# Two dense projections in seven block products, with their operand and product sums on VectorE

## The chip, the core and the metric

The program runs on one core of a Trainium2 chip. A core has TensorE (matmuls into the eight PSUM banks; PE in the rows, PEld its weight loads), VectorE (DVE), ScalarE (ACT), GpSimd (POOL) and SyncE (SP, here the queue that issues the weight loads). Each runs its own instruction stream and they meet by semaphores. The metric is the device time of one execution in microseconds; of the kernel before there are three runs, 2044.44, 2048.15 and 2048.47, median 2048.15.

## The reference, cut to what matters

The model is two blocks on 512 rows of 1024 columns, in float32. The first block mixes by attention, projects and feeds forward; the second block, two layers with mixtures of experts, follows and isn't touched by the change:

```
h = h + mix @ w_out                                  # mix 512 x 1024, w_out 1024 x 1024
hn = rms_norm(h, norm2_g)
h = h + (silu(hn @ w_gate) * (hn @ w_up)) @ w_down   # hidden 512 x 2816, w_down 2816 x 1024
x = rms_norm(h, norm_f_g)
... second_block(x, ...)
```

The change is about the two lines that add to h: the product with w_out (the out projection) and the one with w_down (the down projection).

## The kernel before

The kernel is a list of stages. All engines work through it in order, and after each stage all four of TensorE, VectorE, ScalarE and GpSimd meet at one semaphore (`meet`; `stage_done` counts 4 a stage). Inside a stage they go as far as their semaphores let them.

Activations stand transposed in SBUF, 128 of the contracted dimension on the partitions: `HT` holds the mix and later the normed rows, `hidT` (in tile T) the hidden layer, 22 chunks of 128. The stationary operand of a matmul is a 128 x 128 piece of these (one chunk, one tile of 128 rows), the moving one a 128 x 512 piece of a weight matrix, and the result a tile product of 128 x 512 in one PSUM bank. One such call in the code is two MATMUL records in the trace. The residual h is in `X`, four row tiles of 1024 columns.

Weights go through a ring of six slots of 1 MB (`Ring`, tile `wide`). SyncE issues the loads in the order of planning, and waits with load n until TensorE has counted `weights_used` up to n - 5, that is, has released the slot. `HT` lies behind the ring in the same tile `wide`.

`Linear` is a projection. It goes through the 1024 columns in two blocks of 512. The first block goes chunk group by chunk group over the four row tiles (L329, or L315 for the part begun early), the second, `last_block` (L358), tile by tile, so that each row tile's norm can begin while the next tile's matmuls run. VectorE takes each bank by one add onto X (L3429). When a row tile is complete, its norm follows: ScalarE squares the row and takes the root (L502, L504; L626, L628), VectorE takes the reciprocal and scales the row (L509, L511; L641, L643), TensorE transposes two tiles at a time in a `turn` (16 instructions, L533), and ScalarE and VectorE copy the result to HT (L547, L549, L551).

Out projection: 8 chunks x 4 tiles x 2 blocks = 64 calls. Twelve of them, the first slot for three tiles, are issued by `begin` (L315) from the attention stage ahead of it. The turn of tiles 0 and 1 stands behind the matmuls of tile 2. After the last tile TensorE begins the next stage's first matmuls (`between`, L3081), which hide the last tile's norm.

Gate/up stage: 22 pairs of gate and up products, TensorE's L3081; beside them VectorE sums the second block's modulation rows (L1187), whose weights GpSimd loads.

Down projection: 22 x 4 x 2 = 176 calls. Its norm is double (`RowAndTileNorm`): the row is scaled for the block's output and stored, and normed again for the next block, together with two context tiles that are loaded at the stage's start. The context tiles' turn stands behind tile 1, the one of tiles 0 and 1 behind tile 2. At the end the next stage's first matmuls (L1646, L1679) hide the last tile's norm.

Of the kernel before, what the change touches and what calls it, by code (L numbers as in the profile page):

```python
# [178 lines left out]
class Stage:  # L179
# [5 lines left out]
    def tensor(self, pe):  # L185
        pass
# [40 lines left out]
class Ring:  # L227
    def __init__(self, k):
        self.k, self.loads, self.next = k, [], 0
        self.landed_at, self.count = [], [0] * SLOTS  # L230
        self.early, self.behind = set(), {}
# [18 lines left out]
    def fill(self, sp):  # L250
        sp.wait_ge(self.k.x_landed_in[ST - 2], 16)
        for n, parts in enumerate(self.loads):
            if parts is None:
                continue
            if isinstance(parts, ExpertLoads):
                parts.fill(sp)
                continue
            if n in self.early:
                continue
            if n >= SLOTS:  # L260
                sp.wait_ge(self.k.weights_used, n - SLOTS + 1)
            if n in self.behind:
                self.behind[n].await_first_rows(sp)
            self.load(sp, n)

# [18 lines left out]
class Linear(Stage):  # L284


    def __init__(self, k, lhs, nk, w, width, tiles, take, owners=None, rows=P, norm=None):
# [10 lines left out]
        self.norm = norm(done) if callable(norm) else norm and TileNorm(k, norm, done, 0 if n == 8 else 4, inside=True)  # L298
        self.stores = callable(norm)
        self.begun, self.between, self.after = 0, None, None  # L300

    def gpsimd(self, pool, ch):
        if self.stores:
            self.norm.gpsimd(pool)

    def begin(self, pe, tiles):
# [78 lines left out]
    def scalar(self, act, ch):  # L385
        self._take(act, "act", ch)
        if self.norm:
            self.norm.scalar(act, ch)

# [211 lines left out]
class RowAndTileNorm:  # L601
# [58 lines left out]
    def gpsimd(self, pool):  # L660
# [41 lines left out]
class PairAttention(Stage):  # L702
# [108 lines left out]
    def tensor(self, pe):  # L811
# [71 lines left out]
        if self.then:  # L883
# [3 lines left out]
            self.then.begin(pe, 3)  # L887
# [672 lines left out]
class EvenIn(Stage):  # L1560
# [89 lines left out]
    def begin(self, pe, norm, projection):  # L1650
# [4 lines left out]
        projection.banks.taken(pe, len(projection.banks.owners) - 2)  # L1655
# [1475 lines left out]
def two_blocks(nc, A, C, out, scratch):  # L3131
    ctx = ExitStack()
    with ctx:
# [175 lines left out]
        k.both_done = tally("both_done")  # L3309
        k.mods_ready = sem("mods_ready")  # L3310
# [119 lines left out]
        projection.early.then = Linear(k, hT, DK, A["w_out"][0], D, seq, residual, ["dve"] * 8, norm=[(seq, gain(1), None)])  # L3430
# [11 lines left out]
        def mod_sets(l, w, both):  # L3442
# [5 lines left out]
            def gcol(r):  # L3448
# [7 lines left out]
        shrink = Linear(k, lambda c, t: hidT[:, c, t * P:(t + 1) * P], FFN // P, A["w_down"][0], D, seq, residual,  # L3456
                        ["dve"] * 8, norm=lambda done: RowAndTileNorm(
                            k, mod_sets(0, 0, True)[::-1], rowgain, rows, done, (k.small_landed, start.base + 32),
                            away, [(evenrope, C["rope"])]))
# [211 lines left out]
```

## Time and profile before

| | us |
|---|---|
| median of three runs | 2048.15 (2044.44 to 2048.47) |
| profiled execution, span from first to last instruction | 2041.3 |
| its own time outside the span | not given apart |
| out projection, first matmul to the next stage's first | 320.60 to 378.76 |
| gate/up stage | to 703.5 |
| down projection | 703.55 to 859.22 |

The span comes from one execution taken by the hardware profiler; the runs were timed apart from it. Times in rows are in us from the span's start. A row of a timeline gives start, length, engine, line, operation, the tiles written and read, and how many instructions it merges; in brackets is how long the engine was idle before, and whose work ended that. DVEq, ACTq and POOLq are the engines' sequencers, where the meeting of a stage is seen. A row of a stretch gives its length, busy us and count of PE, PEld, DVE, ACT and POOL, then the granted TensorE clock as a share of 2.4 GHz (0.50 is 1.2 GHz), the DMA engines' share and GB/s.

### The profile page before, as it was taken

How to read it: one execution, taken by the hardware profiler on the slowest of the kernel's cores; microseconds unless marked ns; L12 is line 12 of the kernel's file. 1: busy time of each engine (PE TensorE's matmuls, PEld its weight loads, DVE VectorE, ACT ScalarE, POOL GpSimd, SP SyncE). 2: the span in 40 equal slices, each digit the busy share in tenths (PEclk: the TensorE clock that was granted, in tenths of full speed). 3: DMA queues.
4: the chain of work that ended last, by engine and by line, in shares of the span. 5: the costliest groups of instructions: out<-in, count | busy, mean ns of one | idle time of the engine just before them, and what ended most of it. 6: DMA issues, size and time to landing. Idle time of an engine off the chain costs nothing.

```text
span 2041.3 us, 28960 instructions
## 1 busy us (share of the span) xinstructions
PE 1919.5 (94%) x11010; PEld 1050.4 (51%) x11010; DVE 1113.7 (55%) x1860; ACT 643.1 (32%) x1274; POOL 250.0 (12%) x260
## 2 busy tenths in 40 slices
PE   7999999999999999999999999899997999999993
PEld 4544875544444444555655774543335578645330
DVE  2001772387787401257773652667765757457774
ACT  2011661200000000242222650346652656323551
POOL 3000110011111100002200001611102000041101
PEclk9999999999999999999999999999998989999997
DMA  8633101477666421410210102679967020039995
GB/s 264 160 83 124 54 12 42 144 247 260 224 240 245 147 101 41 131 40 12 83 42 1 63 2 84 243 313 340 357 257 260 1 83 2 35 130 371 380 418 197
DMA packets 105559, 318.11 MB, mean 156 GB/s; under 512 B 8967, under 2 KB 42919, under 8 KB 86992
## 3 DMA queue, kind: packets, MB, share of 16 engines
q1 hardware_dynamic: 75008, 184.79, 25.2%
q0 software_dynamic: 25168, 112.53, 15.5%
q10 hardware_dynamic: 5248, 18.94, 2.3%
q8 instruction: 90, 1.47, 0.3%
q14 instruction: 45, 0.37, 0.1%
HBM read 285.72 MB, written 35.76 MB: 157 GB/s over the span
## 4 chain that ended last, share of the span: by engine, by line
PE 74%; issue 8%; DVE 6%; DMA 5%; PEld 5%; PEldq 1%; ACT 1%; POOL 1%; DVEq 0%; ACTq 0%; POOLq 0%; SPq 0%
PE ps L3081 15%; PE ps L2512 7%; PE ps L358 7%; PE ps L1703 6%; PE ps L329 6%; PE ps L833 5%; PE ps L879 4%; PE ps L2882 4%; PE ps L854 4%; PE ps L2533 3%; PE ps L1679 2%; DMA X<-moe_rows,row_token 2%; PEld ps L1426 2%; PE ps L1426 1%; PE ps L2504 1%
## 5 line engine op out<-in xcount | busy, mean ns | idle before, releaser
L3081 PE MATMUL ps<-wide 128*128 128x512 f32 (+1 forms) x736 | 306.5, 575 | 1.9 <-issue 1.7
L3081 PEld LDWEIGHTS ps<-wide 128*128 128x128 f32 x736 | 138.3, 190 | 166.2 <-issue 164.1
L2512 PE MATMUL ps<-wide,X 128*32 x448 | 199.2, 598 | 2.1 <-DVE X L2683 2.1
L2512 PE MATMUL ps<-Z,X 128*32 128x512 f32 x1344 | 199.6, 598 | 0.0
L1703 PE MATMUL ps<-wide 128*128 128x512 f32 (+1 forms) x384 | 148.9, 544 | 0.5 <-issue 0.5
L1187 DVE SCALAR_TENSOR_TENSOR Z<-Z,wide 128x2048 f32<-128x2048 f32 x56 | 131.6, 2350 | 2.8
L833 PE MATMUL ps<-T 64*128 64x256 f32 (+1 forms) x888 | 109.7, 377 | 8.7 <-DVE nm L972 6.8
L1426 PE MATMUL ps<-wide 128*128 128x512 f32 x256 | 113.8, 602 | 2.1 <-issue 1.0
L2512 PEld LDWEIGHTS ps<-wide,X 128*32 128x32 f32 x448 | 47.2, 110 | 125.4 <-issue 125.4
L393 ACT ACTIVATE T<-ps 128x512 f32<-128x512 f32 (+2 forms) x139 | 70.8, 537 | 129.3 <-PE ps L1426 111.5
L904 ACT ACTIVATE T<-T,nm 128x768 f32<-128x768 f32 (+3 forms) x112 | 86.7, 775 | 77.3 <-DVE nm L972 77.3
L1703 PEld LDWEIGHTS ps<-wide 128*128 128x128 f32 x384 | 72.1, 191 | 69.0 <-issue 65.6
L3116 ACT ACTIVATE Z<-ps 128x512 f32<-128x512 f32 x22 | 13.1, 597 | 289.7 <-PE ps L3081 289.7
L3429 DVE TENSOR_TENSOR X<-ps,X 128x512 f32<-128x512 f32 x16 | 11.1, 691 | 171.1 <-PE ps L329 98.5
L2533 PE MATMUL ps<-T,gw 128*32 x328 | 100.7, 592 | 2.3 <-DVE X L2690 1.4
L833 PEld LDWEIGHTS ps<-T 64*128 64x128 f32 x888 | 86.2, 192 | 30.2 <-issue 14.0
L395 DVE COPY T<-ps 128x512 f32<-128x512 f32 (+2 forms) x113 | 69.6, 636 | 58.5 <-PE ps L1426 47.8
L879 PE MATMUL ps<-T,Z 128*64 128x128 f32 x1504 | 98.9, 278 | 0.4 <-ACT wide L920 0.4
L358 PE MATMUL ps<-wide 128*128 128x512 f32 x224 | 97.6, 593 | 0.3
L2533 PE MATMUL ps<-X,gw 128*32 128x512 f32 x208 | 93.5, 592 | 0.0
L2533 PE MATMUL ps<-wide,gw 128*32 128x512 f32 x208 | 93.5, 592 | 0.0
L502 ACT ACTIVATE T<-X 128x1024 f32<-128x1024 f32 x24 | 25.3, 1056 | 199.3 <-DVEq L3470 128.9
(408 smaller groups left out, 3380.9 us busy)
## 6 DMA issues: line engine op xcount, KB each, us to landing
wide<-in_experts SPq DMA_DIRECT2D x64, 1024.0 KB, 9.5
Z<-in_mod_w POOLq DMA_DIRECT2D x32, 1024.0 KB, 5.3
T<-in_experts SPq DMA_DIRECT2D x32, 1024.0 KB, 11.5
X<-in_mod_w POOLq DMA_DIRECT2D x16, 1024.0 KB, 5.5
moe_out<-X ACTq DMA_DIRECT2D x28, 512.0 KB, 8.4
wide<-in_w_gate SPq DMA_DIRECT2D x22, 512.0 KB, 5.4
wide<-in_w_up SPq DMA_DIRECT2D x22, 512.0 KB, 6.5
wide<-in_w_in SPq DMA_DIRECT2D x10, 1024.0 KB, 10.4
```

What stands on the lines that cost most here:

```text
L329: last = pe.matmul(self.banks.bank(u0 + i)[0:self.rows, 0:cn], self.lhs(k0 + c, t), w[:, c, :], start=(k0 + c == 0), stop=(k0 + c == self. ...
L358: last = pe.matmul(self.banks.bank(u0 + i)[:, 0:cn], self.lhs(k0 + c, t), w[:, c, :], start=(k0 + c == 0), stop=(k0 + c == self.nk - 1))
L833: last = pe.matmul(self.S(i, h)[:, at:at + m], q, keys, start=True, stop=True)
L854: last = pe.transpose(self.t.bank(c)[:, b * P:(b + 1) * P], src, k.ident[:, :])
L879: last = pe.matmul(k.ps[64 * h:64 * h + 64, 7, t * P:(t + 1) * P], u["values"][b](h), self.PT[:, j % 2, h, b * P:(b + 1) * P], start=(b * ...
L904: last = act.activation(p, p, ACT.Exp, scale=-1.0, bias=k.nm[:, pi % 2, c:c + 1], accum_out=k.den[:, pi % 2, c:c + 1])
L1187: ins = dve.scalar_tensor_tensor(acc, w, by, acc, ALU.mult, ALU.add)
L1426: last = pe.matmul(self.banks.bank(u), w, k.HT[:, c, 0:SEQ], start=(c == 0), stop=(c == DK - 1))
L1703: last = pe.matmul(self.lin.bank(u)[:, 0:cn], k.HT[:, c, t * P:(t + 1) * P], w[:, c % 4, :], start=(c == 0), stop=(c == DK - 1))
L2512: last = pe.matmul(ps[rows, t % 2, :], mo.xT[:, c, rows], w_rows, start=(c == 0), stop=(c == DK - 1))
L2533: last = pe.matmul(ps[rows, 5 + hf, :], mo.hidT[:, c, rows], w_rows, start=(c == 0), stop=(c == 1))
L3081: last = pe.matmul(self.gu.bank(u)[:, columns], w, self.rhs(c)[:, columns], start=(c == 0), stop=(c == DK - 1))
```

## The change

Both projections become a stage of a new class, `SevenProducts`. With the contracted dimension, the rows and the columns each cut in two, a block product of 2 x 2 by 2 x 2 needs eight products of halves; the class makes seven, over sums and differences of the operands (the scheme of Strassen in Winograd's form). Rows are cut into tiles 0, 1 (low) and 2, 3 (high); `b11`, `b12`, `b21`, `b22` are the quarters of the weight matrix (first index: half of the contracted dimension, second: columns). Each product is over two row tiles, half of the chunks (4 or 11) and 512 columns.

VectorE makes the sums (`mix`), in place where it can: four of activations, S1 to S4 in the prediction (S1 = high0 + high1, S2 = low0 - high0 in place of high0, S3 = low0 - S1 in place of low0, S4 = low1 - S3 in place of low1), and four of weights (T1 = b12 - b11 in place of b11, T3 = b22 - b12 in place of b12, T2 = b22 - T1 in place of T1, T4 = b21 - T2 in place of b21). A product is two tile products, one a row tile; the fourteen tile products of a stage are numbered 1 to 14 in TensorE's order. TensorE's products, in order, in banks a, d, c, f (two each): low0 b11; low1 b21; S1 T1; S2 T3; then, on top of what the bank holds, S4 b22 in c, S3 T2 in a, high1 T4 in f. VectorE adds a bank to X, and some banks to two or three quarters of X, 18 adds a stage in place of 8 (`add`).

TensorE waits for a sum by `operands_mixed`, and for a bank's add by `products_added` before it goes on in the same bank. The four row tiles are complete with tile products 11 to 14 (the two of a's second product, then of f's). The turns keep their numbers: a turn that stood behind tile 1 stands behind a's second product, one behind tile 2 between f's two tiles.

In the down projection `b11` and `b21` take the ring's six slots. `b12` and `b22` are loaded by two DMAs of 11 x 128 rows each (`load_apart`) into the space of HT and the end of Z, after SyncE has seen all engines leave the gate/up stage. In the out projection all quarters lie in the ring, one slot each. The out projection's `begin` issues the first product (8 calls) ahead of the stage. Ring slots are released in two groups, before the last product and at the end.

```
+class SevenProducts(Stage):
+    WIDTH = 512
+    def __init__(self, k, lhs, nk, w, first_sum, banks, norm, apart=None, begun=0):
...
+        self.pieces = [(c, min(4, self.half - c)) for c in range(0, self.half, 4)]
...
+        self.t1, self.t3, self.t2, self.t4 = 2, 3 + n, 4 + 2 * n, 4 + 3 * n
...
+    def load_apart(self, sp):
+        sp.wait_ge(self.k.stage_done, 4 * self.begun)
+        for i, (to, k0) in enumerate(((self.b12, 0), (self.b22, self.half))):
+            src = self.w[k0 * P:(k0 + self.half) * P, self.WIDTH:2 * self.WIDTH].rearrange("(c p) n -> p c n", p=P)
+            sp.dma_start(to, src).then_inc(self.k.quarter_landed[i].sem, 16)
...
+    def product(self, pe, i, name, left, right, first, ready=None):
+        k, bank = self.k, self.bank(name, i)
+        for piece, (c0, cn) in enumerate(self.pieces):
+            if ready:
+                ready(piece)
+            w = self.right(right, piece)
+            for c in range(cn):
+                last = pe.matmul(bank, left[:, c0 + c, i * P:(i + 1) * P], w[:, c, :], start=(first and c0 + c == 0),
+                                 stop=(c0 + c == self.half - 1), skip_group_check=not first)
+        last.then_inc(k.products_full.sem, 1)
...
+    def tensor(self, pe):
...
+        if not self.started:
+            self.begin(pe)
+        for i in range(2):
+            self.product(pe, i, "d", low[1], "b21", True, lambda piece: k.rg.await_landed(pe, self.b21[piece]))
+        for i in range(2):
+            self.product(pe, i, "c", self.s1, "b11", True, lambda piece: self.await_mixed(pe, self.t1 + piece + 1))
+        self.await_mixed(pe, self.t3 + len(self.pieces))
+        for i in range(2):
+            self.product(pe, i, "f", high[0], "b12", True)
+        self.await_b22(pe)
+        self.await_mixed(pe, self.t2)
+        for i in range(2):
+            self.await_added(pe, 5 + i)
+            self.product(pe, i, "c", low[1], "b22", False)
+        for i in range(2):
+            self.await_added(pe, 1 + i)
+            self.product(pe, i, "a", low[0], "b11", False, lambda piece: self.await_mixed(pe, self.t2 + piece + 1))
+        self.await_mixed(pe, self.t4 + len(self.pieces))
+        pe.drain().then_inc(k.weights_used, len(self.pieces) if self.apart else 3)
+        self.await_added(pe, 10)
+        self.turns(pe, 1)
+        for i in range(2):
+            self.await_added(pe, 7 + i)
+            self.product(pe, i, "f", high[1], "b21", False)
+            self.turns(pe, 2 + i)
+        pe.drain().then_inc(k.weights_used, len(self.pieces))
...
+    def vector(self, dve, ch):
...
+        self.mix(dve, self.s1, high[0], high[1], ALU.add)
+        self.mix(dve, high[0], low[0], high[0], ALU.subtract)
+        self.add(dve, 1, "a", 0, 0, 0)
+        self.add(dve, 2, "a", 1, 1, 0)
+        self.await_b12(dve)
+        for i in pieces:
+            x = self.right("b11", i)
+            self.mix(dve, x, self.right("b12", i), x, ALU.subtract)
...
+        for i in range(2):
+            self.add(dve, 11 + i, "a", i, i, 1)
+            self.add(dve, 11 + i, "a", i, i + 2, 1)
+            self.add(dve, 11 + i, "a", i, i + 2, 0)
+            self.tile_ended(dve, ch, i)
+        for i in range(2):
+            self.add(dve, 13 + i, "f", i, i + 2, 0)
+            self.tile_ended(dve, ch, 2 + i)
+        self.norm.vector(dve, ch)
...
-        projection.early.then = Linear(k, hT, DK, A["w_out"][0], D, seq, residual, ["dve"] * 8, norm=[(seq, gain(1), None)])
+        projection.early.then = SevenProducts(k, k.HT, DK, A["w_out"][0], k.Z[:, 0:D], (0, 2, 4, 6),
+                                              lambda done: TileNorm(k, [(seq, gain(1), None)], done, 0, inside=True))
...
-        shrink = Linear(k, lambda c, t: hidT[:, c, t * P:(t + 1) * P], FFN // P, A["w_down"][0], D, seq, residual,
...
+        shrink = SevenProducts(k, hidT, FFN // P, A["w_down"][0], rows[:, 0:3, :].rearrange("p t n -> p (t n)"), (4, 0, 2, 6),
...
+                               (wide[:, SLOTS * SLOT:SLOTS * SLOT + DK * NT * P], k.Z[:, 7 * D:]), len(stages))
```

TensorE's order in the out projection before. Calls are counted here, and equal ones in a row merged; `ps` is PSUM, `wide` the ring and HT, `ident` the identity of a transpose, L3081 the gate/up stage:

```order
L315 MATMUL ps<-wide 128x512 x12
L329 MATMUL ps<-wide 128x512 x20
L358 MATMUL ps<-wide 128x512 x24
L533 MATMUL ps<-ident,T 128x128 x16
L358 MATMUL ps<-wide 128x512 x8
L3081 MATMUL ps<-wide 128x256 x8
L533 MATMUL ps<-ident,T 128x128 x16
```

And now; L484 is the new products' line, with S1 in Z, and lines of unchanged code have moved by 210:

```order
L484 MATMUL ps<-wide 128x512 x16
L484 MATMUL ps<-wide,Z 128x512 x8
L484 MATMUL ps<-wide 128x512 x28
L743 MATMUL ps<-ident,T 128x128 x16
L484 MATMUL ps<-wide 128x512 x4
L3291 MATMUL ps<-wide 128x256 x8
L743 MATMUL ps<-ident,T 128x128 x16
```

There are 56 calls for 64, and between the first turn and the stage's end stand 4 calls, as against 8.

VectorE's order in the out projection before, from its first add onto X (L3429) to the copies behind the first turn (L551):

```order
L3429 TENSOR_TENSOR X<-ps,X 128x512 x5
L509 RECIPROCAL rstd<-ss 128x1
L511 TENSOR_SCALAR T<-X,rstd 128x1024
L3429 TENSOR_TENSOR X<-ps,X 128x512
L509 RECIPROCAL rstd<-ss 128x1
L511 TENSOR_SCALAR T<-X,rstd 128x1024
L3429 TENSOR_TENSOR X<-ps,X 128x512
L509 RECIPROCAL rstd<-ss 128x1
L511 TENSOR_SCALAR T<-X,rstd 128x1024
L551 TENSOR_SCALAR wide<-ps,gains 128x256 x4
```

And now, of the same place the sums of operands (L577) and the adds (L586) up to tile 1's scaled row; the last seven adds before the first reciprocal are those of products 7 to 10 and three of product 11:

```order
L577 TENSOR_TENSOR wide<-wide 128x4x256
L586 TENSOR_TENSOR X<-ps,X 128x512 x2
L577 TENSOR_TENSOR wide<-wide 128x2048 x2
L586 TENSOR_TENSOR X<-ps,X 128x512 x7
L719 RECIPROCAL rstd<-ss 128x1
L721 TENSOR_SCALAR T<-X,rstd 128x1024
L586 TENSOR_TENSOR X<-ps,X 128x512 x3
L719 RECIPROCAL rstd<-ss 128x1
L721 TENSOR_SCALAR T<-X,rstd 128x1024
```

Three adds stand ahead of tile 0's reciprocal and three between its scaled row and tile 1's reciprocal, where one add stood.

## Rows read from the trace of the kernel before

**Rows 1.** The page: busy us by engine; the chain that ended last, by engine

```profile
PE 1919.5 (94%) x11010; PEld 1050.4 (51%) x11010; DVE 1113.7 (55%) x1860; ACT 643.1 (32%) x1274; POOL 250.0 (12%) x260
...
PE 74%; issue 8%; DVE 6%; DMA 5%; PEld 5%; PEldq 1%; ACT 1%; POOL 1%; DVEq 0%; ACTq 0%; POOLq 0%; SPq 0%
```

**Rows 2.** Stretches (out projection, gate/up stage, down projection): length, busy us by engine, clock

```profile
320.60:378.70 58.10, 57.45 (x146) 25.77 (x144) 10.12 (x19) 7.67 (x15) 1.26 (x1) 1.00 0.16 49
378.70:703.50 324.80, 321.57 (x872) 145.26 (x872) 234.58 (x145) 17.54 (x30) 41.87 (x72) 1.00 0.65 225
703.50:859.20 155.70, 155.09 (x384) 70.13 (x385) 17.52 (x32) 16.36 (x33) 3.63 (x6) 1.00 0.28 96
```

**Rows 3.** TensorE's timeline, down projection: start us, length us, instructions

```profile
703.55 75.80 PE L329 MATMUL ps<-wide,T 128*128 128x512 f32 x176 [0.74 <-DVEq L3559]
779.45 38.03 PE L358 MATMUL ps<-wide,T 128*128 128x512 f32 x88
817.32 1.91 PE L533 MATMUL ps<-ident,Z 128*128 128x128 f32 x16
...
859.22 1.93 PE L1646 MATMUL ps<-wide 128*32 128x256 f32 x32 [0.47 <-issue]
```

**Rows 4.** TensorE's timeline, out projection

```profile
320.60 10.57 PE L315 MATMUL ps<-wide 128*128 128x512 f32 x24
331.40 17.41 PE L329 MATMUL ps<-wide 128*128 128x512 f32 x40 [0.23 <-POOLq L3559]
...
369.61 1.91 PE L533 MATMUL ps<-ident,T 128*128 128x128 f32 x16
371.36 7.03 PE L358 MATMUL ps<-wide 128*128 128x512 f32 x16
378.76 1.53 PE L3081 MATMUL ps<-wide 128*128 128x256 f32 x6 [0.36 <-issue]
```

**Rows 5.** VectorE's instructions by shape: count, busy us, mean ns

```profile
L3009 DVE TENSOR_TENSOR Z<-Z 128x1024 f32<-128x1024 f32 x6 | 7.3, 1218 | 9.8 <-DMA Z<-moe_out,token_rows 9.8
...
L1971 DVE TENSOR_TENSOR T<-T 128x3072 f32<-128x3072 f32 x1 | 3.4, 3357 | 0.0
```

**Rows 6.** VectorE's timeline, out projection (idle before it, and what ended that)

```profile
338.62 0.69 DVE L3429 TENSOR_TENSOR X<-ps,X 128x512 f32<-128x512 f32 x1 [16.51 <-PE ps L329]
...
359.65 0.16 DVE L509 RECIPROCAL rstd<-ss 128x1 f32<-128x1 f32 x1 [2.88 <-ACT ss L504]
359.85 0.75 DVE L511 TENSOR_SCALAR T<-X,rstd 128x1024 f32<-128x1024 f32 x1
362.95 0.69 DVE L3429 TENSOR_TENSOR X<-ps,X 128x512 f32<-128x512 f32 x1 [2.34 <-PE ps L358]
...
365.38 0.75 DVE L511 TENSOR_SCALAR T<-X,rstd 128x1024 f32<-128x1024 f32 x1
```

**Rows 7.** VectorE's timeline, down projection

```profile
817.52 0.69 DVE L3429 TENSOR_TENSOR X<-ps,X 128x512 f32<-128x512 f32 x1 [12.52 <-PE ps L358]
...
823.05 0.75 DVE L511 TENSOR_SCALAR Z<-X,rstd 128x1024 f32<-128x1024 f32 x1
```

**Rows 8.** TensorE's timeline near 990 us

```profile
990.69 2.08 PE L1728 MATMUL ps<-X 64*128 64x128 f32 x16 [2.43 <-DVE X L1955]
```

**Rows 9.** Single microseconds there: busy us by engine, granted clock

```profile
990.00:991.00 1.00, 0.31 (x2) 0.34 (x4) 1.00 (x2) 1.00 (x1) 0.00 (x0) 0.76 0.00 0
...
993.00:994.00 1.00, 1.00 (x3) 0.82 (x3) 1.00 (x2) 0.00 (x0) 1.00 (x1) 0.53 0.00 0
```

**Rows 10.** The down projection's loads: a stretch with its DMA GB/s

```profile
705.00:710.00 5.00, 5.00 (x13) 2.22 (x12) 0.00 (x0) 0.00 (x0) 0.09 (x1) 1.00 1.05 395
```

**Rows 11.** The page, DMA issues: count, KB each, us to landing

```profile
wide<-in_experts SPq DMA_DIRECT2D x64, 1024.0 KB, 9.5
```

**Rows 12.** VectorE beside GpSimd, near 918 us: VectorE's timeline

```profile
918.79 4.82 DVE L1940 TENSOR_TENSOR X<-X,T 128x1536 f32<-128x1536 f32 x1
```

**Rows 13.** GpSimd's timeline there

```profile
918.57 3.41 POOL L2021 TENSOR_TENSOR X<-X,T 128x1536 f32<-128x1536 f32 x1
```

More of the change, by code:

```diff
@@ L230, in __init__ @@
         self.landed_at, self.count = [], [0] * SLOTS
-        self.early, self.behind = set(), {}
+        self.early, self.behind, self.apart = set(), {}, {}
     def plan(self, parts):
@@ L264, in fill @@
             self.load(sp, n)
+            if n in self.apart:
+                self.apart[n].load_apart(sp)
     def load(self, sp, n):
@@ L297, in __init__, with begin @@
         done = lambda eng, i: self.banks.taken(eng, n - len(tiles) + i)
-        self.norm = norm(done) if callable(norm) else norm and TileNorm(k, norm, done, 0 if n == 8 else 4, inside=True)
-        self.stores = callable(norm)
+        self.norm = norm and TileNorm(k, norm, done, 0 if n == 8 else 4, inside=True)
         self.begun, self.between, self.after = 0, None, None
[L302 to L306, printed above, removed]
+    def begin(self, pe, tiles=3):
         self.begun = tiles
@@ L658, in tensor, with gpsimd @@
         self.norm.tensor(pe)
-    def gpsimd(self, pool):
+    def gpsimd(self, pool, ch):
         k = self.k
@@ L886, in tensor @@
                 pe.wait_ge(k.packs_scaled.sem, self.mul + self.before)
-            self.then.begin(pe, 3)
+            self.then.begin(pe)
     def scalar(self, act, ch):
@@ L1654, in begin @@
             norm.norm.pair_taken(pe, p)
-        projection.banks.taken(pe, len(projection.banks.owners) - 2)
+        projection.first_banks_free(pe)
         self.k.rg.await_landed(pe, self.rank_slot)
@@ L3309, in two_blocks @@
         k.both_done = tally("both_done")
+        k.quarter_landed = [tally(f"quarter_landed_{i}") for i in range(2)]
+        k.products_full, k.products_added, k.operands_mixed = tally("products_full"), tally("products_added"), tally("operands_mixed")
         k.mods_ready = sem("mods_ready")
@@ L3455, in two_blocks @@
         rows = k.Z[:, D:7 * D].rearrange("p (t n) -> p t n", n=D)
-        shrink = Linear(k, lambda c, t: hidT[:, c, t * P:(t + 1) * P], FFN // P, A["w_down"][0], D, seq, residual,
-                        ["dve"] * 8, norm=lambda done: RowAndTileNorm(
-                            k, mod_sets(0, 0, True)[::-1], rowgain, rows, done, (k.small_landed, start.base + 32),
-                            away, [(evenrope, C["rope"])]))
+        htflat = wide[:, SLOTS * SLOT:SLOTS * SLOT + DK * NT * P]
+        shrink = SevenProducts(k, hidT, FFN // P, A["w_down"][0], rows[:, 0:3, :].rearrange("p t n -> p (t n)"), (4, 0, 2, 6),
+                               lambda done: RowAndTileNorm(
+                                   k, mod_sets(0, 0, True)[::-1], rowgain, rows, done, (k.small_landed, start.base + 32),
+                                   away, [(evenrope, C["rope"])]),
+                               (wide[:, SLOTS * SLOT:SLOTS * SLOT + DK * NT * P], k.Z[:, 7 * D:]), len(stages))
         add(Together(k, start, shrink))
```

109 lines of the change are left out of this document (added).

## The prediction

> **What bounds the kernel now.** I read the page's first part, then the chain that ended last, then the two stages by stretch, then engine by engine in order of time. TensorE is busy 1919.5 us of a span of 2041.3, and 74% of the chain is its matmuls [rows 1]; matmuls overlap, so I take a stage's pace from the spacing of starts, not from busy time. In the down projection TensorE is busy 155.09 of 155.70 us and VectorE only 17.52; in the out projection 57.45 of 58.10 and 10.12 [rows 2]. So both stages are TensorE's, with an idle VectorE beside it: work taken off TensorE shortens them, and work given to VectorE is free as long as it is ready in time. The gate/up stage between them is TensorE's as well (321.57 of 324.80), and it runs at that pace while VectorE is busy 234.58 us with two-operand work [rows 2]: VectorE reading SBUF does not slow TensorE. A gain in the out projection is therefore passed on, not absorbed.
>
> **Price of one call.** A call with 512 columns is two instructions in the trace (88 calls, 176 records). From 779.45 to 817.32 us there are 88 records: 37.87/88 = 0.430 us each, 0.861 a call [rows 3].
>
> **Down projection.** 8 products x 2 tiles x 11 calls = 176 become 7 x 2 x 11 = 154. 22 x 0.861 = **18.9 us** removed. The drains (one in the middle, one at the end) and the two turns inside are as many as before. What could give this back:
>
> Operand sums. VectorE adds from SBUF at 1218 ns for 1024 elements and 3357 for 3072 [rows 5]: (3357 - 1218)/2048 = 1.044 ns an element, so 2.29 us for 2048, 1.75 for 1536, 3.09 for 2816. Four activation sums (2816) and four weight sums (2048 + 2048 + 1536 = 6.33 us) are 12.4 + 25.3 = 37.7 us; ten more product adds at 0.69 [rows 6] are 6.9. VectorE then has some 62 us of work in 137. Order matters more than the sum. The stage starts at 703.55 [rows 3]; a tile product is 9.47 us. S1 and S2 end by 709.8; tile product 2 ends at 722.5 and two adds are done by 723.5; T1's first piece is ready at 725.8 and TensorE wants it after four tile products, at 741.4: 15.6 us of cover. T3 ends at 739.3 against 760.3. T2 and T4 wait for tile product 6 (760.3) and end near 768 and 774, wanted at 798 and 817. I cost all of it at zero.
>
> Late weights. The right-hand quarters, 11 x 128 x 512 x 4 bytes = 2.88 MB each, can't be loaded until the gate/up stage has ended, since they land where its operands lie. Ahead of the first there are up to 1.84 MB of the lower left quarter and GpSimd's 1.57 MB: 6.29 MB. The stretch 705 to 710 moved 395 GB/s [rows 10]: 15.9 us, so near 719, with the second near 727. T1 needs the first by 739.1. The other bound is a 1024 KB load that took 9.5 us to land, 110 GB/s [rows 11]; it is taken up below. I take the first, which is the same weight matrix at the same place. Cost zero.
>
> Ring slots come free in two steps, three before the last two tile products and three at the end, where they came one by one. The next stage's first three loads thus start earlier, the other three a little later than now; they are wanted only after its first two groups of columns. Zero.
>
> The end. A tile's chain from the start of the last add to its normed row took 817.52 to 823.80 = 6.28 us [rows 7]. With three adds for tiles 0 and 1 it is about 8.1 us, under the 9.47 of a tile product, so VectorE keeps up: the pair of tiles 0 and 1 is normed 17.6 us after tile product 11, and TensorE asks for it 9.47 + 0.4 + 1.75 + 9.47 = 21.1 us after. Behind the last tile product there is one add and the same chain as now. Zero.
>
> **Out projection.** 64 calls become 56: 8 x 0.861 = 6.9 us removed. Here products are short (4 calls, 3.44 us) and the cover thin. The begin ahead of the stage is 8 calls, not 12; it ends at 320.60 + 16 x 0.430 = 327.48, and with the 0.48 us that lay between (331.40 less 320.60 + 24 x 0.430) the stage starts at 327.96 [rows 4]. VectorE: S1, S2 (1.22 each), two adds, T1 (2.29), with 0.04 between (359.65 + 0.16 to 359.85) [rows 6]: T1 at 334.2; TensorE wants it at 334.8. That is 0.6 us of cover; should it fail, the cost is tenths. T3 comes at 337.8 against 341.7, T2 at 345.1 against 355.5.
>
> The new wait is at the first turn, which now stands between the two last tile products. It needs tiles 0 and 1 normed, and their sums end only with tile products 11 and 12, at 327.96 + 9 x 3.44 = 358.9 and 362.4. VectorE starts 0.34 us after a product's last matmul (338.62 against 331.40 + 16 x 0.430) [rows 4, 6]. Three adds end at 361.4; the reciprocal follows 2.88 us after the add (this includes ScalarE's first use of the square root), the scaled row ends 359.85 + 0.75 - 359.65 = 0.95 after that starts: 365.2. VectorE stands in that wait with product 12's adds behind it. They end at 367.4; from an add's end to the row's end it is 365.38 + 0.75 - 363.64 = 2.49 us [rows 6]: 369.9. TensorE has finished its tile product at 362.4 + 0.4 + 3.44 = 366.2 and waits **3.7 us**, with the last tile product queued behind the turn. Then the turn (371.36 - 369.61 = 1.75), 3.44 and 0.5: the next stage's matmuls begin at 375.6 where they began at 378.76 [rows 4]. So 6.9 - 3.7 = **3.2 us** gained.
>
> The wait may cost the clock. Near 990 us TensorE waited 2.43 us [rows 8], and then ran at 1.2 GHz in place of 2.4 from the middle of the microsecond at 990 to that of 993 [rows 9]: 3.4 us, of which half is lost, 1.7. The out projection has 1.00 throughout now [rows 2]. Bounds 0 and 1.7; a wait of 3.7 us is nearer to that row, so I take **1.7**. The Trainium skill ("TensorE: Matmul & The Clock Gate", Why this matters for your kernels) warns of idle gaps between bursts of matmuls for this reason; by it the 1.7 is charged, without it the sum would be 22.1.
>
> **Sum.** 18.9 + 3.2 - 1.7 = 20.4 us off the profiled span: 2020.9. That execution's time is not given apart from its span; the median of the runs, 2048.15, is 6.9 above it. 2048.15 - 20.4 = **2027.8**. With the clock kept, 2026.1; with the runs' own scatter (2044.44 to 2048.47) 2022; with the short covers of the out projection and half of its gain gone, and scatter upward, 2035.
>
> **Rivals.**
> Transfers (slower). If the right-hand quarters land at 110 GB/s, the first comes 57.2 us after 702 and T1's first piece at 761.6 instead of 741.4: 20.2 us; the second lands at 785.6, T3 ends at 791.9 and TensorE wants it at 780.5: 11.4 more. 31.6 - 20.4 = 11.2 us slower, 2059. It decides from a total lateness of 20 us. Against it: 395 GB/s at this very place [rows 10]; the slow row [rows 11] is a median of loads with others in flight.
>
> VectorE slowed. An add of 1536 elements took 4.82 us [rows 12] beside GpSimd's own add [rows 13], where the line above gives 1.75: a factor of 2.7. With it the out projection's T1 comes 7.4 us late and T3 2.5 more, then 0.6, and the down projection's T3 6.2: 16.7 of 20.4 us lost, 2044. Against it: GpSimd has 1.26 and 3.63 us of work in the two stages [rows 2], the first over before the sums start, the second DMA issues. The Trainium skill ("SBUF — State Buffer", Who interferes with whom) says that a VectorE instruction with two SBUF inputs contends with a GpSimd instruction that reads SBUF; every operand sum is of that form, but by that rule too there is nothing here to contend with.
>
> Given back later: a later stage starts by something that doesn't move with TensorE, say a transfer. 2041 or more. Against it: 74% of the chain is TensorE's, 5% DMA [rows 1].
>
> **Chances.** Forecast 0.87 (2022 to 2035). VectorE slowed 0.05, of which 0.03 still ends faster by over 0.2% (4.1 us, about what a measurement can tell from no change). Transfers 0.05, 0.01 of it only partly late. Given back 0.03, 0.02 of it within 0.2%. Faster 0.91, same 0.04, slower 0.05.
>
> **What would show it.** Down projection: 308 records at a spacing of 0.430 us, no wait for operand sums, some 137 us. Out projection: one wait of about 3.7 us before the first turn, released by VectorE's scaled row, and a stretch at 1.2 GHz behind it. The forecast is wrong if TensorE waits for a weight sum or for the right-hand quarters, or if the span shrinks by less than the two stages do.

## The result and the profile after

| | median us | fastest to slowest | runs |
|---|---|---|---|
| before | 2048.28 | 2044.44 to 2048.47 | 4 |
| changed | 2033.99 | 2030.73 to 2035.21 | 4 |

The medians are 14.3 us apart. The ratio of the runs is 0.9937, with a 95% interval of [0.9923, 0.9951], which is 12.9 us less (10.0 to 15.8). The forecast was 2027.8, 20.4 us less. It had the direction, and 2034.0 lies inside its range, but the gain is some two thirds of what was forecast.

The page's first part and the chain by engine, answering to [rows 1]:

```profile
PE 1896.8 (93%) x10950; PEld 1040.3 (51%) x10950; DVE 1178.6 (58%) x1904; ACT 643.4 (32%) x1274; POOL 249.0 (12%) x260
...
PE 66%; DMA 6%; DVE 5%; issue 4%; PEldq 1%; PEld 1%; ACT 1%; POOL 0%; DVEq 0%; POOLq 0%; ACTq 0%; SPq 0%
```

TensorE has 22.7 us less busy time, VectorE 64.9 us more. The four stretches of the changed kernel: the out projection, the gate/up stage, the down projection, and the piece behind it up to the wide products of the next stage (the first three answer to [rows 2]; columns as there: length, busy us and count of TensorE's matmuls, its weight loads, VectorE, ScalarE, GpSimd, then granted clock, DMA share, GB/s):

```profile
319.47:377.62 58.15, 53.74 (x131) 24.80 (x129) 30.34 (x37) 7.84 (x15) 1.26 (x1) 0.94 0.17 54
377.62:702.42 324.80, 321.57 (x873) 145.25 (x873) 234.55 (x145) 17.54 (x30) 41.84 (x72) 1.00 0.64 223
702.42:839.28 136.86, 136.14 (x340) 61.78 (x341) 61.75 (x58) 16.36 (x33) 3.62 (x6) 1.00 0.28 103
839.28:853.89 14.61, 9.48 (x81) 6.41 (x81) 5.93 (x11) 5.43 (x12) 1.07 (x2) 0.85 0.70 234
```

The fourth stretch of the kernel before, by the same view:

```profile
859.22:869.63 10.41, 8.62 (x80) 6.23 (x81) 5.55 (x10) 5.42 (x12) 1.07 (x2) 1.00 0.61 210
```

The down projection went from 155.67 us (start of its first matmul to the start of the next stage's) to 136.86: 18.8 less, with the clock at 1.00 throughout. The gate/up stage is unchanged. The out projection took 58.16 and takes 58.15: its eight fewer calls gave nothing. And the piece behind the down projection, which no call was taken from, went from 10.41 to 14.61. That is where to look.

TensorE's timeline in the out projection, answering to [rows 4] (start, length, instructions, and in brackets the idle time before them and what ended it):

```profile
361.69 3.67 PE L484 MATMUL ps<-wide 128*128 128x512 f32 x8 [0.26 <-issue]
368.89 3.67 PE L743 MATMUL ps<-ident,T 128*128 128x128 f32 x16 [3.53 <-DVE T L721]
372.36 4.89 PE L484 MATMUL ps<-wide 128*128 128x512 f32 x8
377.62 1.75 PE L3291 MATMUL ps<-wide 128*128 128x256 f32 x7 [0.36 <-issue]
```

Then the microseconds from 368.13 to 374.95 alone, by stretch, for the granted clock:

```profile
368.13:374.95 6.82, 6.06 (x20) 4.51 (x21) 3.79 (x8) 3.08 (x7) 0.00 (x0) 0.50 0.65 205
```

TensorE stands still for 3.53 us at the first turn, until VectorE's scaled row T is there (the 3.7 of the forecast). From 368.13 it has a clock of 0.50, 1.2 GHz, for 6.8 us: the turn takes 372.36 - 368.89 = 3.47 us where it took 1.75, and from the start of the last tile product to the next stage's first matmul it is 5.26 us, where it is 3.96 at full clock (375.43 to 379.39 in e6, below). The wait and the clock together are 6.5 of the 6.9 us saved by the eight calls.

TensorE's timeline in the down projection, answering to [rows 3]:

```profile
702.42 38.03 PE L484 MATMUL ps<-wide,T 128*128 128x512 f32 x88 [0.75 <-DVEq L3774]
740.29 19.05 PE L484 MATMUL ps<-wide,Z 128*128 128x512 f32 x44
...
816.24 1.94 PE L743 MATMUL ps<-ident,Z 128*128 128x128 f32 x16 [0.25 <-issue]
...
839.28 1.93 PE L1856 MATMUL ps<-wide 128*32 128x256 f32 x32 [0.47 <-issue]
...
845.19 1.97 PE L743 MATMUL ps<-ident,Z 128*128 128x128 f32 x16 [0.32 <-DVE Z L721]
851.67 1.93 PE L1856 MATMUL ps<-wide 128*32 128x256 f32 x16 [4.51 <-POOLq L3774]
853.89 8.27 PE L1889 MATMUL ps<-wide 128*128 128x512 f32 x16 [0.29 <-issue]
```

No wait stands between 702.42 and 816.24, where every operand sum is wanted. In the last rows TensorE waits 4.51 us, before the matmuls at 851.67, for GpSimd's queue. In the kernel before the same matmuls (L1646) waited 1.18 us, and for ScalarE's:

```profile
868.27 1.07 PE L1646 MATMUL ps<-wide 128*32 128x256 f32 x16 [1.18 <-ACTq L3559]
869.63 7.11 PE L1679 MATMUL ps<-wide 128*128 128x512 f32 x16 [0.29 <-issue]
```

The chain of waits of the changed kernel from 838 to 856 us says what GpSimd's queue was waiting for (start, length, what):

```profile
842.86 0.54 POOL T L877
843.40 7.49 DMA rows_away<-X
...
850.92 0.70 POOLq L3774
```

GpSimd issues a load of the rope table and then, at 843.40, a store of a normed row tile, `rows_away<-X`, and the store lands 7.49 us later. The DMA issues of that stretch, after (839 to 851) and before (862 to 868), with KB each and median us to landing:

```profile
wide<-in_ev_w_in SPq DMA_DIRECT2D x2, 1024.0 KB, 8.8
wide<-in_ev_w_in SPq DMA_DIRECT2D x1, 512.0 KB, 12.2
rows_away<-X POOLq DMA_DIRECT2D x1, 512.0 KB, 7.5
```

```profile
rows_away<-X POOLq DMA_DIRECT2D x1, 512.0 KB, 3.9
```

The store of 512 KB took 3.9 us to land and takes 7.5. Beside it run three loads of the next stage, 2.5 MB, that were not there in the kernel before: its loads had gone out one at a time, and the last of them, 512 KB issued near 858.8 us and 5.1 us under way, was over 0.6 us after the store was issued at 863.34.

### The profile page after: what moved, and what is told of

The parts are those of the page before. It is cut to its first block, busy times and chain, and to the rows that moved or that the text cites. A ratio compares the mean times of both kernels' runs of the same rounds, so it can differ in the third digit from the quotient of the medians.

```text
span 2032.2 us, 28926 instructions
## 1 busy us (share of the span) xinstructions
PE 1896.8 (93%) x10950; PEld 1040.3 (51%) x10950; DVE 1178.6 (58%) x1904; ACT 643.4 (32%) x1274; POOL 249.0 (12%) x260
## 4 chain that ended last, share of the span: by engine, by line
PE 66%; DMA 6%; DVE 5%; issue 4%; PEldq 1%; PEld 1%; ACT 1%; POOL 0%; DVEq 0%; POOLq 0%; ACTq 0%; SPq 0%
PE ps L3291 15%; PE ps L484 8%; PE ps L2722 7%; PE ps L1913 6%; PE ps L3092 4%; PE ps L355 3%; PE ps L1043 3%; DMA X<-moe_rows,row_token 3%; PE ps L1089 3%; PE ps L1064 3%; PE ps L2743 3%; PE ps L326 2%; PE ps L1889 2%; PE ps L2714 1%; PE ps L1275 1%
## 5 line engine op out<-in xcount | busy, mean ns | idle before, releaser
L1636 PE MATMUL ps<-wide 128*128 128x512 f32 x256 | 113.8, 602 | 2.1 <-issue 1.0
L484 PE MATMUL ps<-wide,T 128*128 128x512 f32 x220 | 95.3, 593 | 0.7 <-DVEq L3774 0.7
L1089 PEld LDWEIGHTS ps<-T,Z 128*64 128x64 f32 x1504 | 80.6, 136 | 13.2 <-issue 13.2
```

Of the source, the lines that this page charges most:

```text
L484: last = pe.matmul(bank, left[:, c0 + c, i * P:(i + 1) * P], w[:, c, :], start=(first and c0 + c == 0), stop=(c0 + c == self.half - 1), sk ...
L1089: last = pe.matmul(k.ps[64 * h:64 * h + 64, 7, t * P:(t + 1) * P], u["values"][b](h), self.PT[:, j % 2, h, b * P:(b + 1) * P], start=(b * ...
L1636: last = pe.matmul(self.banks.bank(u), w, k.HT[:, c, 0:SEQ], start=(c == 0), stop=(c == DK - 1))
```

## Experiments

All were timed in five rounds beside the kernel before. "Stage to stage" is read from each kernel's own trace: the out projection from its first matmul to the gate/up stage's, the down projection from its first matmul to the next stage's, the tail from there to that stage's first product of 512 columns. "Low" is how long the clock stood at 0.50 at the out projection's turn and at the tail.

| | ratio to before, 95% | median us | out projection | down projection | tail | low, turn / tail |
|---|---|---|---|---|---|---|
| before | | 2045 to 2048 | 58.16 | 155.67 | 10.41 | 0 / 0 |
| changed | 0.9937 [0.9923, 0.9951] | 2033.99 | 58.15 | 136.86 | 14.61 | 6.8 / 6.8 |
| e8 changed again | 0.9947 [0.9934, 0.9960] | 2034.38 | 56.50 | 136.90 | 14.29 | 3.4 / 6.8 |
| e1 down only | 0.9936 [0.9920, 0.9951] | 2034.00 | 58.16 | 136.90 | 14.93 | 0 / 6.8 |
| e2 out only | 0.9991 [0.9982, 1.0000] | 2044.82 | 56.58 | 155.67 | 10.41 | 3.4 / 0 |
| e3 late release | 0.9916 [0.9903, 0.9930] | 2028.87 | 56.50 | 136.32 | 10.95 | 3.4 / 0 |
| e11 e3 again | 0.9913 [0.9900, 0.9926] | 2028.07 | 56.50 | 136.33 | 10.95 | 3.4 / 0 |
| e4 earlier norm | 0.9928 [0.9915, 0.9941] | 2032.09 | 52.01 | 136.87 | 14.56 | 0 / 3.4 |
| e10 e4 again | 0.9915 [0.9898, 0.9931] | 2026.82 | 52.01 | 136.87 | 14.65 | 0 / 3.4 |
| e6 filler | 0.9924 [0.9910, 0.9938] | 2031.26 | 55.19 | 136.87 | 14.17 | 0 / 3.4 |
| e5 both (e3 and e4) | 0.9905 [0.9893, 0.9918] | 2028.02 | 52.02 | 136.32 | 10.95 | 0 / 0 |
| e9 e5 again | 0.9901 [0.9887, 0.9916] | 2026.20 | 52.01 | 136.32 | 10.96 | 0 / 0 |
| e7 before, late release | 1.0022 [1.0012, 1.0032] | 2049.60 | 58.16 | 155.70 | 14.18 | 0 / 3.4 |

**Each half alone.** e1 puts the out projection back to eight products, e2 the down projection.

```diff
-        projection.early.then = SevenProducts(k, k.HT, DK, A["w_out"][0], k.Z[:, 0:D], (0, 2, 4, 6),
-                                              lambda done: TileNorm(k, [(seq, gain(1), None)], done, 0, inside=True))
+        projection.early.then = Linear(k, hT, DK, A["w_out"][0], D, seq, residual, ["dve"] * 8, norm=[(seq, gain(1), None)])
```

> Seven products in the down projection alone; the out projection is the old one. Theory (the out projection gives nothing: its wait of 3.5 us and a low clock of 6.8 us take back the 6.9 us saved): same time as with both, 2034 within 1.5 us, and the out projection lasts 58.2 us as before. Rival (the out projection gives the forecast 1.5 to 3.2 us and the missing time went elsewhere): 2035.5 to 2037.2.

```diff
-        shrink = SevenProducts(k, hidT, FFN // P, A["w_down"][0], rows[:, 0:3, :].rearrange("p t n -> p (t n)"), (4, 0, 2, 6),
-                               lambda done: RowAndTileNorm(
+        shrink = Linear(k, lambda c, t: hidT[:, c, t * P:(t + 1) * P], FFN // P, A["w_down"][0], D, seq, residual,
+                        ["dve"] * 8, norm=lambda done: RowAndTileNorm(
...
```

> Seven products in the out projection alone; the down projection is the old one, with its ring slots released one by one. Theory: within 1 us of the kernel before (2048.3), with a wait of 3.5 us at the first turn, a low clock of 6.8 us behind it, and no wait for GpSimd at the end of the down projection. Rival: 1.5 to 3.2 us faster than before, 2045 to 2046.8.

The down projection alone has the whole gain, as far as intervals of some 3 us either way can tell: 0.9936 against 0.9937 for the change as a whole. The out projection alone gives 0.9991, whose interval ends at 1.0000. Its trace gives 58.16 - 56.58 = 1.6 us, because the low clock lasted half as long here:

```profile
371.47 3.35 PE L751 MATMUL ps<-ident,T 128*128 128x128 f32 x16 [3.53 <-DVE T L729]
374.66 3.60 PE L492 MATMUL ps<-wide 128*128 128x512 f32 x8
378.63 3.69 PE L3299 MATMUL ps<-wide 128*128 128x256 f32 x16 [0.37 <-issue]
```

```profile
370.95:374.36 3.41, 2.89 (x14) 2.89 (x15) 1.83 (x4) 2.23 (x5) 0.00 (x0) 0.50 1.08 349
```

The wait is the same 3.53 us to the hundredth. The turn costs 3.19 (371.47 to 374.66), but the last tile product ran at full clock again. So the out projection's own edit is worth 0 or 1.6 us, by the length of the low stretch. e1 came out as its theory said. e2 did not: its median is 2.0 us below the 2046.86 of the kernel before in the same job, as its rival said, and the low clock was half as long as expected.

**Tail: when the ring's slots come back.** The changed kernel gives back the last three slots of the weight ring with the last matmul, ahead of the turn. e3 gives them back behind the turn, so that the three loads start later.

```diff
-        pe.drain().then_inc(k.weights_used, len(self.pieces))
+        if not self.apart:
+            pe.drain().then_inc(k.weights_used, len(self.pieces))
         self.between(pe, self.norm)
         self.norm.tensor(pe)
+        if self.apart:
+            pe.drain().then_inc(k.weights_used, len(self.pieces))
```

> Both projections as changed, but in the down projection the last three ring slots are released after the last turn, so the three weight loads start some 8 us later, behind the store of the last rows. Theory (these loads hold up the store that GpSimd awaits before the stage can end): the store lands in about 4 us and not 7.5, the wait of 4.5 us at the stage's end shrinks to 1.2, the low clock of 6.8 us behind it (2.1 us lost) goes: 5.4 us faster than the change, 2028.6. If the clock falls all the same, 2030.7. Rival (the store is slow for itself, or the stage's end hangs on something else): 2034.

The store's landing and TensorE's tail in e3:

```profile
rows_away<-X POOLq DMA_DIRECT2D x1, 512.0 KB, 3.9
```

```profile
848.03 1.07 PE L1859 MATMUL ps<-wide 128*32 128x256 f32 x16 [1.18 <-ACTq L3777]
849.39 7.10 PE L1892 MATMUL ps<-wide 128*128 128x512 f32 x16 [0.29 <-issue]
```

3.9 us again, the wait is 1.18 and ends with ScalarE's queue, as before, and the clock stays. The loads start later, and no matmul waits for them. Ratio 0.9916, 2028.87, where 2028.6 was expected. The drain that goes with the release moves behind the turn too: the next stage's first matmuls start 0.5 us earlier for it, and the turn behind them waits 0.5 us longer, so the drain is worth nothing here.

e7 is the same question put to the kernel before: eight products, nothing else changed, and the last three slots given back together.

```diff
-                if i == len(self.tiles) - 1 and n != slots[-1][2]:
+                if i == len(self.tiles) - 1 and n != slots[-1][2] and not (self.stores and n >= slots[3][2]):
                     k.rg.released(last)
-        pe.drain().then_inc(k.weights_used, 1)
+        pe.drain().then_inc(k.weights_used, 3 if self.stores else 1)
```

> The kernel before (eight products), with one edit: the down projection's last three ring slots are given back together after its last product, so that three loads of 1024, 1024 and 512 KB start at once beside GpSimd's last store. Theory (that store's landing is what the changed kernel waits for, and it lands late because three loads run beside it): the wait for GpSimd's queue at the end of the down projection grows from under 1.2 to about 4.5 us and the clock falls behind it; 3 to 5.5 us above the kernel before, 2050 to 2053 beside 2047. Rival (the store is late in the changed kernel because VectorE's sums hold GpSimd up, or because the store is issued later against the last product; the loads do nothing): unchanged within 1.5 us, wait as in the kernel before. Since the slots are given back after the store is issued or later than in the changed kernel, a smaller effect of 1 to 3 us would be read as the loads' share only in part.

```profile
rows_away<-X POOLq DMA_DIRECT2D x1, 512.0 KB, 7.1
```

```profile
873.84 1.91 PE L1646 MATMUL ps<-wide 128*32 128x256 f32 x16 [4.13 <-POOLq L3559]
876.05 4.31 PE L1679 MATMUL ps<-wide 128*128 128x512 f32 x8 [0.30 <-issue]
```

The store takes 7.1 us, TensorE waits 4.13 for GpSimd's queue (the second row of the timeline ends with the view, at 880 us), and the kernel is 1.0022 [1.0012, 1.0032] of the kernel before: 4.5 us slower, within the theory's 3 to 5.5. Its VectorE does no operand sum at all. The loads beside the store are the cause, shown from both sides: moving them away takes the wait out of the changed kernel, and moving them there puts it into the old one.

**Out projection: when the norm may start.** In the changed kernel the norm of a row tile waits for a count of product sums. The eleventh tile product is added into three places: the first of these adds completes tile 0, the other two go to tile 2. The norm of tile 0 waits for all three (13), that of tile 1 likewise (16), where 11 and 14 are enough. The edit holds for both projections, but only the out projection gets shorter by it.

```diff
-        self.await_added(eng, (13, 16, 17, 18)[i])
+        self.await_added(eng, (11, 14, 17, 18)[i])
```

> Both projections as changed, but a row tile counts as complete with the first of its tile product's three adds (the one that writes this tile), so that ScalarE squares it beside the other two. Theory (the wait at the out projection's first turn is VectorE's and ScalarE's chain of two tiles): tile 1 is normed at about 367 and not 369.9 in the profile before's times, the wait falls from 3.5 us to under 1, the low clock behind it goes: 2.7 + 3.4 = 6.1 us faster than the change, 2027.9. If the clock falls all the same, 2031.3. Rival (TensorE's wait has another cause): 2034.

```profile
365.50 1.97 PE L743 MATMUL ps<-ident,T 128*128 128x128 f32 x16 [0.33 <-DVE T L721]
367.31 3.60 PE L484 MATMUL ps<-wide 128*128 128x512 f32 x8
```

```profile
319.26:371.27 52.01, 50.77 (x130) 22.68 (x129) 30.30 (x37) 7.67 (x15) 1.26 (x1) 1.00 0.18 58
```

The wait is 0.33, the clock 1.00, and the out projection takes 52.01: the 6.1 us are there in the trace, in this kernel and again in e10, e5 and e9. In the time they show less clearly: e4 came to 2032.09 where 2027.9 was expected, and its interval overlaps the changed kernel's; e10, the same kernel, came to 2026.82 (ratios 0.9928 and 0.9915).

e6 leaves the wait and fills it: four matmuls whose result nobody reads stand ahead of the first turn.

```diff
             self.product(pe, i, "f", high[1], "b21", False)
+            if not self.apart and i == 0:
+                for _ in range(4):
+                    pe.matmul(k.ps[:, 2, :], k.ident[:, :], k.Z[:, 0:512], start=True, stop=True)
             self.turns(pe, 2 + i)
```

> The changed kernel with four matmuls of 512 columns, whose result nobody reads, ahead of the out projection's first turn (4 x about 0.86 us = 3.44 us at 128 x 512, an estimate from the down projection's calls at four records of 0.215 us each if a call is 0.215, so 0.9 us for the four by the shorter reading): they fill part of the wait of 3.53 us. Theory (the low clock behind the turn comes from TensorE's standing still): the wait shrinks by what the fillers take, the end of the turn stays where it was or the clock stays at 1.00; the out projection takes 54.7 to 56.5 us in place of 58.15, and the kernel 2030.5 to 2032.5. Rival (the clock falls here whatever TensorE does in the wait): the low stretch of 3.4 to 6.8 us stays, the out projection 56.5 to 58.2, and the kernel 2034, within 1 us of the changed one.

```profile
366.42 3.67 PE L484 MATMUL ps<-wide 128*128 128x512 f32 x8 [0.25 <-issue]
369.93 3.60 PE L523 MATMUL ps<-Z,ident 128*128 128x512 f32 x8
373.63 1.96 PE L746 MATMUL ps<-ident,T 128*128 128x128 f32 x16
375.43 3.60 PE L484 MATMUL ps<-wide 128*128 128x512 f32 x8
```

```profile
324.20:379.39 55.19, 54.21 (x138) 24.20 (x137) 30.34 (x37) 7.67 (x15) 1.26 (x1) 1.00 0.18 57
```

The turn starts 7.2 us after the tile product before it, as in the changed kernel (361.69 to 368.89), but it takes 1.80 us, and the clock is 1.00. The out projection takes 55.19, and the kernel 2031.26, both as the theory said, though the kernel's interval alone would not tell it from the changed one. So the low clock comes from TensorE's standing still: useless work in the same gap keeps it away. And 58.15 - 55.19 = 3.0 us is what the low clock cost the changed kernel's out projection, against 56.50 - 55.19 = 1.3 where the stretch is 3.4 us long.

**Both together, and again.** e5 has the edits of e3 and e4. With it ran e8, the changed kernel unaltered; then e9, e10 and e11, which are e5, e4 and e3 once more, because e5's time had not fallen by what its trace showed.

> The changed kernel with both single edits tried so far: the down projection's last three ring slots given back after the last turn, and the norm of a row tile allowed to start when its own last sum is done instead of two sums later. Theory (two separate losses, one at the end of each projection): the gains add. 2034.0 for the changed kernel, less 5.1 (measured for the slots alone), less 2 to 6 for the norm (1.9 by the median of its own run, 6.1 by its trace): 2023 to 2027, ratio about 0.989. In the trace no wait for GpSimd's queue above 1.5 us at the end of the down projection, no wait above 0.5 us at the out projection's first turn, and full clock in both. Rival (the time gained at one place is taken back by a transfer that is late at a later one): 2028 to 2032, no better than the slots alone, with a new wait of 2 us or more for a DMA queue after 860.

> The changed kernel once more, unaltered, beside the other three on one chip, with more rounds. Theory: 2034 within 2 us, ratio 0.993 to the kernel before; at the out projection's first turn the wait of 3.5 us and a stretch at half clock that is 3.4 or 6.8 us long, at the end of the down projection the wait of 4.5 us for GpSimd's queue with such a stretch. Rival (the first profile was an odd execution): one of the two waits is missing, or the out projection shows 51 us, the 6.9 us shorter that seven products give without the wait.

> Both edits once more, beside each edit alone, to see whether the 6 us that the norm's edit shows in its trace are there in the time as well. From the start of the out projection to the stage behind the down projection the trace of the kernel before took 549.0 us, that of both edits 524.1: 24.9 us less, but the timed ratio 0.9905 gives 19.4. Theory (nothing is given back; the rest of the program differs by the length of its low-clock stretches from execution to execution): the same stretch again 524.1 within 0.5 us, and over two jobs a ratio of 0.989 to 0.990. Rival (some 5 us are given back later in the program): ratio 0.990 to 0.992 again, and the stretch behind the down projection longer than the kernel before's by 5 us or more.

> The norm's edit alone once more. Theory: the stretch from the out projection to the stage behind the down projection 528.2 us within 2 (20.8 below the kernel before; the low stretch at the down projection's end may take some of it), ratio 0.990 to 0.991. Rival (given back later): ratio 0.992 to 0.994 again, as in the first job, while the stretch is as short as before.

> The late release alone once more. Theory: the stretch 528.6 to 530.2 us (by whether the low clock behind the out projection's turn lasts 3.4 or 6.8 us), ratio 0.990 to 0.992. Rival (given back later): 0.992 to 0.993, and 3 us or more above the norm's edit together with it.

TensorE's timeline of e5 at the first turn, and at the tail:

```profile
365.59 3.67 PE L484 MATMUL ps<-wide 128*128 128x512 f32 x8 [0.26 <-issue]
369.61 1.97 PE L746 MATMUL ps<-ident,T 128*128 128x128 f32 x16 [0.35 <-DVE T L724]
```

```profile
846.10 1.07 PE L1859 MATMUL ps<-wide 128*32 128x256 f32 x16 [1.18 <-ACTq L3777]
847.46 7.11 PE L1892 MATMUL ps<-wide 128*128 128x512 f32 x16 [0.29 <-issue]
```

Both waits are gone, and e5 has the lowest ratios: 0.9905 [0.9893, 0.9918] and 0.9901 [0.9887, 0.9916], some 17 to 20 us below the kernel before and 6 to 8 below the changed one; the intervals overlap those of e3 and e11. e8 came as expected: 2034.38, with waits of 3.53 and 4.22 us.

From the out projection's first matmul to the end of the tail e5's trace is 524.1 us long where the kernel before took 549.0: 24.9 less, in both executions alike (e10's 528.3 and e11's 528.6 were as expected too). The time shows 17 to 20. In one job e9 is 1.9 us below e11 where their traces differ by 4.5 up to there. e5 missed its expected 2023 to 2027 by 1 us, and lies at the edge of its rival's 2028 to 2032. The wait that this rival asked for isn't there: behind 860 us TensorE's longest wait for a DMA is 1.8 us in e5 and 1.9 in the kernel before. Of the repetitions e11 (0.9913) fell in the band of nothing given back, e9 (0.9901) on the border of the two and e10 (0.9915) between them. They didn't decide.

What can be said: behind the tail (from a ScalarE instruction at 903.2 us in the kernel before, the same one in each trace, to the end of the span) three executions with the old down projection took 1138.1, 1136.2 and 1142.9 us, ten with the new 1139.9 to 1146.5. The means are 3.7 us apart, and each group scatters over some 6.7. The 3.7 do not lie at one place: 1.5 of them fall in the first 635 us of that part and 1.8 in the last 200. Some 3 to 4 us may be given back there. That is neither shown nor excluded, and its cause stays open.

## Why the prediction was wrong, and where it held

Two terms of the sum failed: the release of the ring slots, put at zero, cost 5.4 us, and the clock cost 3.0 where 1.7 was charged. The two stages' own costs held.

**Down projection, 18.9: right.** Measured 18.8. The operand sums cost nothing, as argued. VectorE's instructions of the stage by shape (count, busy us, mean ns):

```profile
L577 DVE TENSOR_TENSOR wide<-wide 128x2048 f32<-128x2048 f32 x4 | 9.2, 2290 | 0.1
...
L577 DVE TENSOR_TENSOR T<-T 128x2816 f32<-128x2816 f32 x2 | 6.2, 3088 | 0.0
...
L577 DVE TENSOR_TENSOR wide<-wide 128x1536 f32<-128x1536 f32 x2 | 3.5, 1758 | 0.1
```

2290, 3088 and 1758 ns, against 2.29, 3.09 and 1.75 us interpolated from [rows 5]. No slowing by GpSimd, so that rival fell. So did the slow transfers: the loads ran near the 395 GB/s of [rows 10] (342 to 410 between 705 and 725) and were over by 730, while T1's first piece was wanted at 740 (the second row of the down projection's timeline above):

```profile
725.00:730.00 5.00, 5.00 (x14) 2.13 (x13) 4.93 (x3) 0.00 (x0) 0.00 (x0) 1.00 0.86 317
730.00:735.00 5.00, 5.00 (x13) 2.27 (x12) 4.86 (x3) 0.00 (x0) 0.00 (x0) 1.00 0.00 0
```

**Out projection, 6.9 - 3.7 = 3.2: right to 0.2 us.** With the clock kept it is 58.16 - 55.19 = 3.0 (e6). The wait was forecast at 3.7 and is 3.53, with VectorE's scaled row as its end. VectorE's timeline shows the chain that was worked out, adds, reciprocal, row:

```profile
358.04 2.28 DVE L586 TENSOR_TENSOR X<-ps,X 128x512 f32<-128x512 f32 x3 [2.74 <-PE ps L484]
363.20 0.16 DVE L719 RECIPROCAL rstd<-ss 128x1 f32<-128x1 f32 x1 [2.88 <-ACT ss L714]
...
368.08 0.75 DVE L721 TENSOR_SCALAR T<-X,rstd 128x1024 f32<-128x1024 f32 x1
```

The row for tile 1 is scaled at 368.08 to 368.83; moved by the 1.1 us by which the stage began earlier than forecast (326.86 for 327.96), the forecast's 369.9 is 368.8. But the wait was taken as a price of the change. It is the price of two counts: with them two sums lower (e4) it is gone.

**The clock term, 1.7: mis-sized.** It was taken from one row, a low stretch of 3.4 us [rows 9]. In the profiled execution the stretch was 6.8 us and cost 3.0: the turn 1.7 and the product 1.3 over their time in e6. In e2, e3, e8 and e11 it was 3.4 us behind the same wait and cost 1.3 or 1.4, and the out projection gave 1.6 or 1.7. The upper bound of the term, 1.7, was therefore too low; 3.0 was possible.

**The step that failed: "Ring slots come free in two steps ... Zero."** It asked when the loads' data are wanted, and that was right: nothing waits for them. It did not ask what they run beside. At that place GpSimd stores rows whose landing TensorE's next matmuls wait for, and the store had taken 3.9 us with little beside it. The trace of before had that store, its landing time and the 1.18 us wait that hid it; the forecast spoke of the loads alone. Measured price: the wait 4.51 - 1.18 = 3.3 us, the clock 0.9 in the matmuls at 851.67 (2.22 to the next ones, 1.36 before) and 1.2 in the first wide product of the stage behind (8.27 us at 853.89, 7.11 at 869.63 before): 5.4 us. e3 takes it away, and e3 and e11 are 5.1 and 6.3 us below the changed kernel and its repetition e8 (medians of different jobs).

The Trainium skill ("DMA: Bandwidth & Descriptors", Issuing engines are not separate DMA queues) states that transfers issued by different engines share the same DMA engines and interleave. The trace agrees: a store on GpSimd's queue goes from 3.9 us to land to 7.5 when three loads on SyncE's run beside it.

**The sum.** 18.8 (down) + 0 (out, with this execution's clock) - 5.4 (tail) = 13.4, against 14.3 between the medians and 12.9 by the ratio. Two wrong terms: 5.4 that were costed at nothing, and 1.3 more for the clock.

**Its own sign.** The prediction called itself wrong if the span shrank by less than the two stages do. It did: in the two profiles the stages are 18.8 us shorter and the span 9.1. Of the 9.7 between, 5.4 are the tail. The rest is not in code that was changed: the part ahead of the out projection was 1.1 us shorter, the part behind the tail's first wide product 5.5 us longer.

**The base.** The 6.9 us between the span and the median are not time around the span: time less span is 1.8 us in all 12 profiled executions since. By that the execution shown of before took 2043.1 us (an estimate), 5 below its median. The spans of the first two profiles differ by only 9.1 us for this reason, not by 14.3. Already the part ahead of the out projection, in which the code is the same, takes 319.3 to 326.4 us from execution to execution. The clock stands at 0.50 for 10.2 us of it in the shortest and 23.9 in the longest; half of that difference, 6.8, is nearly the whole 7.1 between them.

**Given back later** as a rival of 0.03: the 5.4 us were lost right behind the two stages. The possible 3 to 4 us behind 903 are the part of it that is open.

## What to carry to other kernels

Ask of a transfer that a change moves not only when its data are wanted, but what else is in flight at its new time and who waits for that: a small store that the next stage needs is the one to look for. In these traces a wait of TensorE of 3.5 us or more cost its own length and a stretch at half clock, so a new wait of 3.5 us ate 4.8 or 6.5; charge both lengths of that stretch that the traces show. And where a wait comes from a count of finished steps, count which of them are needed, before taking it as the change's price.

## What the runs showed of the hardware

All 12 waits of TensorE of 3.5 to 4.8 us in these thirteen traces, at the two places, have a clock of 0.50 that sets in between 2.3 us before and 0.7 us after TensorE starts again: in 8 of them for 3.4 us, in 4 for 6.8. None of the waits up to 1.2 us there has one; the wait of 2.43 us near 990 us [rows 8, 9] had one of 3.4. Which of the two lengths it is differs between executions of one kernel and the same wait, so single traces of one kernel differ by up to 1.7 us at such a place.

The Trainium skill ("TensorE: Matmul & The Clock Gate", Why this matters for your kernels) warns of idle gaps between bursts of matmuls; the filler of e6 bears this out, with 1.00 in place of 0.50 at an unchanged start of the turn.
